# Hybrid S5, attention and MoE layer: the last expert blocks with a split up tile, a two-engine copy, the residual on TensorE and two engines at the end

## The chip, the cores and the metric

The kernel runs on one core of a Trainium2 chip. The metric is the device time of one execution, in microseconds, as the median of several runs. Engines are named as the profile names them: PE (TensorE), PEld (its weight loads), DVE (VectorE), ACT (ScalarE), POOL (GpSimd), SP (SyncE, which issues most DMAs).

## What is computed

One layer for 256 tokens of width 1024: a mixer (an S5 branch and differential attention, both gated), added to the input, and a mixture of 32 experts, four for each token, added again. Only the second part, and the residual h that it is added to, concern the change. Cut from the reference:

```python
h = h + mixed @ w_out[l]
hn = rms_norm(h, norm2_g[l])
h = h + moe_ffn(hn, w_router[l], b_router[l], w_up[l], b_up[l], w_down[l], b_down[l])

# moe_ffn, for the tokens xb that go to expert e:
hup = xb @ w_up[e] + b_up[e]                 # 1024 -> 2048
glu = jnp.minimum(hup[:, 0::2], SWIGLU_LIMIT)
lin = jnp.clip(hup[:, 1::2], -SWIGLU_LIMIT, SWIGLU_LIMIT)
act = glu * jax.nn.sigmoid(SWIGLU_ALPHA * glu) * (lin + 1.0)
y = act @ w_down[e] + b_down[e]              # 1024 -> 1024
out = out.at[row_tok].add(y * row_w)         # weighted sum over a token's experts
```

## The kernel before

All data is float32. After the mixer, the residual h lies in the tile hx (two token tiles t of 128 tokens, 1024 columns in two halves n). Then one expert block runs for each expert, with 64 token slots; here the blocks are 0 to last_b, and last_b is 31. Blocks 3 to last_b-3 run in a loop; the last three are written out one by one, last_b-2 and last_b as odd blocks (parity 1), last_b-1 as an even one.

In a block PE (expert_block, L1036) goes through four up tiles, each 256 rows of w_up, 2 MB: for each row r of a pair, each bank n and each half h one matmul of 64 output columns against 512 weights, into banks B[0] and B[1] (L1066). In the inner blocks the order of the tiles is 2, 0, 1, 3 (ORDER), in the last two blocks 2, 3, 0, 1 (ORDER_LAST). Behind them PE scatters the result of the block before (scatter, L1010) into the sums B[4] to B[7], one bank for each token tile and half, turns the selection for its own scatter (transposes through L619 into B[3]), and gathers and turns the rows of the next block. DVE and ACT meanwhile make the activations act_s from B[0] and B[1] (L1809 to L1817, L1367). PE turns act_s in four transposes into B[3] (L1094), ACT copies them to actT in one instruction (L1372), and PE multiplies them with two down tiles of 2 MB each (L1111) into B[3], which ACT copies to y_s (L1375) for the scatter in the next block.

The last block differs. It turns its selection between its second and third up tile (L1075 to L1077). It scatters the block before in two parts: token tile 0 ahead of the transposes of act_s, token tile 1 behind them, while ACT copies (L1084, L1098). Its last up tile (tile 1) and its second down tile come in two halves, each with a semaphore of its own (up_tail and dn_tail for the first). At the end PE scatters its own result (L1137), and DVE adds each of the four banks to hx (L1896), whereupon SP stores the quarter of the output (L510).

SP issues the weight loads in order, each as soon as PE is done with the tile that lay in the buffer (up_used, dn_used); up tiles 0 and 1 share one buffer each between the parities, tiles 2 and 3 and the down tiles have one for each parity. All weights go through one DMA queue, first in, first out.

Names in the code: up_in[parity][j] and dn_in count landed tiles, act and aT2_ps and aT2 stand for activations made, turned and copied, ysb for y_s copied, summed for a sum complete, fin for a quarter added, fin_out for a store landed. ident is the 128x128 identity.

Of the kernel before, what the change touches and what calls it, by code (L numbers as in the profile page):

```python
# [24 lines left out]
P = 128  # L25
# [35 lines left out]
 sig act aT2_ps aT2 ysb summed up_used dn_used bup_used dsel fin fin_out wr_in loop_z u_turn  # L61
 ahead_in up_tail dn_tail wg gated first_rows row_left row_right cT g1_in gate_ps out_ps rank routed o_read row_used up_half warm""".split()


def mixer_and_experts(nc, a, out):

    ctx = ExitStack()
    with ctx:
# [250 lines left out]
        def _(sp):  # L319
# [175 lines left out]
            sp.wait_ge(s["up_used"], UT * last_b - UT + ORDER_LAST.index(0) + 1)  # L495
            load_up_tile(last_b, last, 1, 0)
            sp.wait_ge(s["up_used"], UT * last_b - UT + ORDER_LAST.index(1) + 1)
            for r, arrived in enumerate((s["up_tail"], up_in[1][1])):
                sp.dma_start(up_w[1][1][:, r], w_up[bass.ds(last, 1), 2 * P:4 * P, :]
                             .rearrange("o (p r) (h n) -> r p (o h) n", r=2, h=2)[r]).then_inc(arrived, 16)  # L500
            sp.wait_ge(s["dn_used"], DT * last_b - 2 * DT + 1)
# [5 lines left out]
            for t in range(TT):  # L507
                for n in range(2):
                    sp.wait_ge(s["fin"], 2 * t + n + 1)
                    sp.dma_start(out[0, P * t:P * t + P, 512 * n:512 * n + 512],  # L510
                                 hx[:, t, 512 * n:512 * n + 512]).then_inc(s["fin_out"], 16)
            sp.wait_ge(s["fin_out"], 64)
# [95 lines left out]
        def _(pe):  # L608
# [426 lines left out]

            def expert_block(b, parity, first=False, ahead=False, next_to_last=False, last_block=False):  # L1036

                pe.wait_ge(s["xg"], 1 if first else b + 2)
                order = ORDER_0 if first else ORDER_LAST if last_block or next_to_last else ORDER
                for j in order:  # L1040
                    if first and j == 1:
                        pe.wait_ge(s["xg"], 2)
                    if last_block and j == order[-1]:
                        pass
                    elif j < SHARED:
                        if ahead and j == 0:
                            pe.wait_ge(s["ahead_in"], 80)
                        else:
# [8 lines left out]
                    if ahead and j == 0:  # L1057
                        rows = [ahead_row, rows[0]]
                    if last_block and j == order[-1]:
# [28 lines left out]
                if not last_block:  # L1088
# [4 lines left out]
                pe.wait_ge(s["swT"], b + 1)  # L1093
                transposes([(B[3][:, P * j:P * j + P], act_s[:, P * j:P * j + P]) for j in range(4)])\  # L1094
                    .then_inc(s["aT2_ps"], 1)
# [37 lines left out]
            expert_block(last_b - 2, 1)  # L1133
            expert_block(last_b - 1, 0, next_to_last=True)
# [6 lines left out]
        def _(act):  # L1141
# [220 lines left out]
            def expert_block(b, last_block=False):  # L1362
                if last_block:
                    selection_turned(b, swT_last)
                for n in range(2):
                    act.wait_ge(s["glu_sb"], 2 * b + n + 1)
                    act.activation(part(sig_t, n), part(glu_t, n), ACT.Sigmoid, scale=ALPHA).then_inc(s["sig"], 1)  # L1367
                if not last_block:
                    selection_turned(b, swT)
                    gathered_rows(b + 2)  # L1370
                act.wait_ge(s["aT2_ps"], b + 1)
                act.activation((actT_last if last_block else actT).rearrange("p a b c -> p (a b c)"), B[3][:, :], ACT.Copy)\  # L1372
                    .then_inc(s["aT2"], 1)
                act.wait_ge(s["dn_used"], DT * b + DT)
                act.activation(y_s, B[3][:, :], ACT.Copy).then_inc(s["ysb"], 1)  # L1375
# [7 lines left out]
            with act.Fori(1, last_b) as b:  # L1383
                expert_block(b)
            expert_block(last_b, last_block=True)


        @block.vector
        def _(dve):
# [500 lines left out]
            with dve.Fori(1, last_b) as b:  # L1890
                expert_block(b, entry(b), entry(b + 1))
            expert_block(last_b, entry(last_b), None)
            for t in range(TT):
# [27 lines left out]
```

## Time and profile before

| | us |
|---|---|
| median of 3 runs (1145.76 to 1146.14) | 1146.06 |
| span of the profiled execution, first to last instruction | 1142.5 |
| what lies around the span, by the difference | 3.6 |
| PE busy, of the span | 1095.7 (96%) |
| DVE, ACT, POOL busy | 298.4, 166.3, 34.1 |
| HBM read and written | 432.01 MB, 1.57 MB |

The page gives no second time for the profiled execution, so its span is set against the median. The granted TensorE clock is at its full level in all slices of the page. A group of PE records is listed with its start, its busy time and its count; an f32 matmul has two records, a transpose one. The busy time of a group goes to the modelled end of its last record, so it can overlap the start of the next group; intervals are therefore best taken from start to start. "[... <-X]" behind a row is idle time of the engine ahead of it and what ended that.

### The profile page before, as it was taken

The page shows a single profiled execution, that of the slowest core. Times are in us where ns is not written, and L with a number is a line of the kernel's source. Part 1 is how long each engine was busy: PE and PEld are TensorE (multiplying, and loading weights), DVE is VectorE, ACT ScalarE, POOL GpSimd, SP SyncE. Part 2 cuts the span into 40 slices and gives each one's busy share as a digit, 9 for nine tenths or more (in the row PEclk, how much of TensorE's full clock was granted, in tenths as well). Part 3 has the DMA queues.
Part 4 walks back from the last instruction along what each step waited for, and adds up shares of the span by engine and source line. Part 5 has one row for each costly group of instructions (what it writes and reads, how often), then busy time and mean ns, then how long its engine had stood idle before and what let it go on. Part 6 is the DMA issues. An engine that isn't in the chain of part 4 may idle for free.

```text
span 1142.5 us, 14277 instructions
## 1 busy us (share of the span) xinstructions
PE 1095.7 (96%) x5292; PEld 446.9 (39%) x5292; DVE 298.4 (26%) x804; ACT 166.3 (15%) x343; POOL 34.1 (3%) x51
## 2 busy tenths in 40 slices
PE   7999999999999999999999999999999999999997
PEld 4468887633333333333333333333333333333332
DVE  5987244242111111111111111111111111111111
ACT  3043440221111111111111111111111111111110
POOL 6020010000000000000000000000000000000000
PEclk9999999999999999999999999999999999999999
DMA  8734489999999999999999999999999999999996
GB/s 229 200 123 87 140 284 352 366 361 403 427 428 427 429 430 427 429 430 428 428 430 429 427 430 427 428 430 427 428 430 428 427 430 429 427 430 429 427 428 269
DMA packets 63578, 435.13 MB, mean 381 GB/s; under 512 B 19856, under 2 KB 28096, under 8 KB 38592
## 3 DMA queue, kind: packets, MB, share of 16 engines
q1 hardware_dynamic: 57776, 433.17, 92.6%
q0 software_dynamic: 608, 1.34, 0.6%
q10 hardware_dynamic: 5168, 0.27, 0.3%
q8 instruction: 17, 0.28, 0.1%
q14 instruction: 9, 0.07, 0.0%
HBM read 432.01 MB, written 1.57 MB: 380 GB/s over the span
## 4 chain that ended last, share of the span: by engine, by line
PE 58%; DMA 38%; DVE 2%; ACT 1%; issue 1%; SPq 0%; DVEq 0%; ACTq 0%
DMA arena<-in_w_up 38%; PE bank L1066 23%; PE bank L1111 9%; PE bank L635 5%; PE bank L673 4%; PE bank L619 3%; PE bank L1010 2%; PE bank L995 2%; PE bank L949 2%; PE bank L873 1%; PE bank L858 1%; PE bank L846 1%; DMA arena<-in_w_in 1%; PE bank L805 1%; PE bank L937 1%
## 5 line engine op out<-in xcount | busy, mean ns | idle before, releaser
L1066 PE MATMUL bank<-arena 128*64 128x512 f32 x2048 | 452.6, 594 | 30.2 <-DMA arena<-in_w_up 29.9
L1066 PEld LDWEIGHTS bank<-arena 128*64 128x64 f32 x2048 | 143.7, 137 | 331.8 <-issue 271.5
L1111 PE MATMUL bank<-arena 128*64 128x512 f32 x1024 | 226.8, 595 | 0.0
L1809 DVE TENSOR_SCALAR arena<-bank 128x256 f32<-128x256 f32 x64 | 27.2, 425 | 499.1 <-PE bank L1066 499.1
L1111 PEld LDWEIGHTS bank<-arena 128*64 128x64 f32 x1024 | 70.7, 137 | 133.9 <-issue 133.1
L1367 ACT ACTIVATE arena<-arena 128x256 f32<-128x256 f32 x64 | 26.6, 417 | 451.7 <-DVE arena L1810 451.7
L619 PEld LDWEIGHTS bank<-arena 128*128 128x128 f32 (+1 forms) x450 | 49.2, 143 | 89.6 <-issue 82.1
L619 PE MATMUL bank<-arena 128*128 128x128 f32 (+1 forms) x450 | 75.2, 290 | 8.9 <-DMA arena<-in_x 5.1
L1010 PE MATMUL bank<-arena 64*128 64x512 f32 x256 | 63.9, 616 | 0.7 <-ACT arena L1375 0.7
L995 PE MATMUL bank<-arena 128*64 128x512 f32 x248 | 60.1, 605 | 0.0
L1774 DVE TENSOR_SCALAR arena<-arena 128x128 f32 (+3 forms) x126 | 33.3, 327 | 92.7 <-issue 92.6
L673 PE MATMUL bank<-arena 128*128 128x256 f32 x256 | 57.0, 379 | 0.1
L1784 DVE TENSOR_TENSOR arena<-bank,arena 128x512 f32<-128x512 f32 x31 | 21.4, 692 | 136.0 <-PE bank L619 136.0
L635 PE MATMUL bank<-arena 128*128 128x512 f32 x128 | 55.6, 594 | 1.0 <-DMA arena<-in_w_in 1.0
L1375 ACT ACTIVATE arena<-bank 128x512 f32<-128x512 f32 x32 | 19.1, 597 | 256.6 <-PE bank L1111 256.6
L673 PEld LDWEIGHTS bank<-arena 128*128 128x128 f32 x256 | 48.2, 190 | 7.1 <-issue 0.8
L1010 PEld LDWEIGHTS bank<-arena 64*128 64x128 f32 x256 | 21.9, 186 | 41.5 <-issue 39.9
L635 PEld LDWEIGHTS bank<-arena 128*128 128x128 f32 x128 | 24.1, 190 | 30.5 <-issue 29.2
L873 PE MATMUL bank<-arena 32*64 32x512 f32 x256 | 34.8, 613 | 0.0
L1812 DVE SCALAR_TENSOR_TENSOR arena<-arena 128x256 f32<-128x256 f32 x64 | 27.2, 425 | 2.2
L1810 DVE TENSOR_SCALAR arena<-bank 128x256 f32<-128x256 f32 x64 | 26.5, 415 | 0.0
L1354 ACT ACTIVATE arena<-bank 128x512 f32<-128x512 f32 x31 | 18.5, 597 | 45.6 <-PE bank L995 45.6
(294 smaller groups left out, 517.0 us busy)
## 6 DMA issues: line engine op xcount, KB each, us to landing
arena<-in_w_up SPq DMA_DIRECT2D x125, 2048.0 KB, 25.5
arena<-in_w_down SPq DMA_DIRECT2D x63, 2048.0 KB, 26.8
arena<-in_w_in SPq DMA_DIRECT2D x16, 1024.0 KB, 6.0
arena<-in_w_up SPq DMA_DIRECT2D x5, 1024.0 KB, 6.4
arena<-in_w_out SPq DMA_DIRECT2D x4, 1024.0 KB, 7.8
arena<-in_w_proj_ssm SPq DMA_DIRECT2D x8, 256.0 KB, 5.8
arena<-in_w_proj_att SPq DMA_DIRECT2D x2, 1024.0 KB, 7.9
arena<-in_w_down SPq DMA_DIRECT2D x2, 1024.0 KB, 31.6
```

Source lines behind the costliest of these rows:

```text
L619: last = pe.transpose(dst, src, ident[0:src.shape[0], 0:src.shape[0]])
L635: last = pe.matmul(B[bank][:, :], tokens[:, 4 * (i % 2) + k, P * t:P * t + P], halves(i)[:, k, :], start=(i % 2 == 0 and k == 0), stop=(i ...
L673: last = pe.matmul(B[n % 2][:, 0:TOK], slot_of(i)[:, k, P * (n % 2):P * (n % 2) + P], xnT[:, k, :], start=(k == 0), stop=(k == KT - 1))
L873: last = pe.matmul(B[n][64 * h:64 * h + 64, :], bsel[rows, :], bup[rows, :], start=True, stop=False, skip_group_check=True)
L995: last = pe.matmul(B[2][64 * n:64 * n + 64, :], selg[:, t, :], hx[:, t, 512 * n:512 * n + 512], start=(t == 0), stop=(t == TT - 1), skip_g ...
L1010: product = pe.matmul(B[4 + 2 * t + n][:, :], turned[r, t, :], y_s[r, :], start=False, stop=last, skip_group_check=True)
L1066: last = pe.matmul(B[n][64 * h:64 * h + 64, :], xg[:, 2 * j + r, :], rows[r][2 * h + n], start=False, stop=(j == order[-1] and r == 1), sk ...
L1111: last = pe.matmul(B[3][64 * n:64 * n + 64, :], (actT_last if last_block else actT)[:, k % 4, k // 4, :], dn_w[parity][k // 4][:, k % 4, 5 ...
L1367: act.activation(part(sig_t, n), part(glu_t, n), ACT.Sigmoid, scale=ALPHA).then_inc(s["sig"], 1)
L1774: last = TS(dst[:, t, :].rearrange("p (d n) -> p d n", d=copies), iota[:, bass.ds(first, SLOTS)].unsqueeze(1).to_broadcast([P, copies, SLO ...
L1809: TS(part(glu_t, n), v[:, 0], LIMIT, None, ALU.min)
L1812: STT(part(lin_t, n), part(lin_t, n), 1.0, part(glu_t, n), ALU.add, ALU.mult)\
```

## The change

Four things are changed, all in the last three blocks and behind them.

1. The last block's third up tile (tile 0) is loaded in two halves, as its fourth tile was already, with a new semaphore up_near for the first half. PE waits for the half that it needs.
2. In the last block the transposes of act_s go two into B[3] and two into B[2]. ACT copies the first pair to actT_last and DVE the second.
3. The residual is added to the sums by PE, as a matmul of the identity with a half of hx: for token tile 0 in block last_b-2, behind its first and its second up tile (tiles 2 and 0), for token tile 1 in block last_b-1, behind its first two (tiles 2 and 3).
4. At the end DVE copies the left half of each token tile from its bank to hx, and SP stores it; ACT copies the right half, waits for its own copy and issues the store itself. DVE no longer adds.

```diff
+            def load_last_rows(j, first):
+                for r, arrived in enumerate((first, up_in[1][j])):
+                    sp.dma_start(up_w[1][j][:, r], w_up[bass.ds(last, 1), 2 * P * j:2 * P * (j + 1), :]
+                                 .rearrange("o (p r) (h n) -> r p (o h) n", r=2, h=2)[r]).then_inc(arrived, 16)
-            load_up_tile(last_b, last, 1, 0)
+            load_last_rows(0, s["up_near"])
             sp.wait_ge(s["up_used"], UT * last_b - UT + ORDER_LAST.index(1) + 1)
-            for r, arrived in enumerate((s["up_tail"], up_in[1][1])):
-                sp.dma_start(up_w[1][1][:, r], ...)
+            load_last_rows(1, s["up_tail"])
...
             for t in range(TT):
-                for n in range(2):
-                    sp.wait_ge(s["fin"], 2 * t + n + 1)
-                    sp.dma_start(out[0, P * t:P * t + P, 512 * n:512 * n + 512],
-                                 hx[:, t, 512 * n:512 * n + 512]).then_inc(s["fin_out"], 16)
+                sp.wait_ge(s["fin"], t + 1)
+                sp.dma_start(out[0, P * t:P * t + P, 0:512], hx[:, t, 0:512]).then_inc(s["fin_out"], 16)
...
+            def residual(t, n):
+                pe.matmul(B[4 + 2 * t + n][:, :], ident, hx[:, t, 512 * n:512 * n + 512], start=False, stop=False,
+                          skip_group_check=True)
...
-                    if last_block and j == order[-1]:
+                    if last_block and j in order[2:]:
                         by_bank = by_row
-                        pe.wait_ge(s["up_tail"], 16)
+                        pe.wait_ge(s["up_tail" if j == order[-1] else "up_near"], 16)
...
-                        if last_block and j == order[-1] and (r, n) == (1, 0):
+                        if last_block and j in order[2:] and (r, n) == (1, 0):
                             pe.wait_ge(up_in[parity][j], 16 * b + 16)
...
+                    if third_last and j in order[:2]:
+                        residual(0, order.index(j))
+                    if next_to_last and j in order[:2]:
+                        residual(1, order.index(j))
...
+                if last_block:
+                    for bank in range(2):
+                        transposes([(B[3 - bank][:, P * j:P * j + P],
+                                     act_s[:, P * (2 * bank + j):P * (2 * bank + j) + P]) for j in range(2)])\
+                            .then_inc(s["aT2_ps"], 1)
...
-                pe.wait_ge(s["aT2"], b + 1)
+                pe.wait_ge(s["aT2"], b + 2 if last_block else b + 1)
...
+                if last_block:
+                    act.activation(actT_last[:, 0:2].rearrange("p a b c -> p (a b c)"), B[3][:, 0:2 * P], ACT.Copy)\
+                        .then_inc(s["aT2"], 1)
...
+            for t in range(TT):
+                act.wait_ge(s["summed"], 2 * t + 2)
+                act.activation(hx[:, t, 512:], B[5 + 2 * t][:, :], ACT.Copy).then_inc(s["fin_right"], 1)
+                act.wait_ge(s["fin_right"], t + 1)
+                act.dma_start(out[0, P * t:P * t + P, 512:], hx[:, t, 512:]).then_inc(s["fin_out"], 16)
...
+            dve.wait_ge(s["aT2_ps"], fourth_last + 5)
+            dve.tensor_copy(actT_last[:, 2:4].rearrange("p a b c -> p (a b c)"), B[2][:, 0:2 * P])\
+                .then_inc(s["aT2"], 1)
             for t in range(TT):
-                for n in range(2):
-                    dve.wait_ge(s["summed"], 2 * t + n + 1)
-                    TTo(hx[:, t, 512 * n:512 * n + 512], hx[:, t, 512 * n:512 * n + 512],
-                        B[4 + 2 * t + n][:, :], ALU.add).then_inc(s["fin"], 1)
+                dve.wait_ge(s["summed"], 2 * t + 1)
+                dve.tensor_copy(hx[:, t, 0:512], B[4 + 2 * t][:, :]).then_inc(s["fin"], 1)
```

## Rows read from the trace of the kernel before

**Rows 1.** The page's head and its row of DMA share, 40 slices of the span.

```profile
span 1142.5 us, 14277 instructions
...
DMA  8734489999999999999999999999999999999996
```

**Rows 2.** The chain that ended last, from 1000 us: start, us, what.

```profile
1037.09 25.49 DMA arena<-in_w_up
...
1062.62 7.09 PE bank L1066 x32
...
1117.03 0.37 PE bank L619 x2
...
1128.39 7.04 PE bank L1111 x32
```

**Rows 3.** The timeline of PE, up tiles of block last_b-2: start, us, engine, what.

```profile
1053.54 3.60 PE L1066 MATMUL bank<-arena 128*64 128x512 f32 x16
1057.72 3.65 PE L1066 MATMUL bank<-arena 128*64 128x512 f32 x16 [0.58 <-DMA arena<-in_w_up]
1062.62 0.65 PE L1066 MATMUL bank<-arena 128*64 128x512 f32 x2 [1.25 <-DMA arena<-in_w_up]
```

**Rows 4.** The view of line 499, the last block's up tile 1 in halves.

```profile
L499 SPq DMA_DIRECT2D arena<-in_w_up x2: 333/333/333, 1097.0 to 1097.5; - x2
...
DMA to landing us min/median/max: 22.4/23.4/24.4
```

**Rows 5.** The timeline of PE, blocks last_b-1 and last_b.

```profile
1082.90 13.90 PE L1066 MATMUL bank<-arena 128*64 128x512 f32 x64
1096.74 1.99 PE L1010 MATMUL bank<-arena 64*128 64x512 f32 x8
...
1103.08 7.09 PE L1111 MATMUL bank<-arena 128*64 128x512 f32 x32
1110.00 7.04 PE L1066 MATMUL bank<-arena 128*64 128x512 f32 x32
...
1117.33 7.09 PE L1066 MATMUL bank<-arena 128*64 128x512 f32 x32
1124.35 1.13 PE L1010 MATMUL bank<-arena 64*128 64x512 f32 x4
```

**Rows 6.** The timeline of PE from 200 us, full 128x128 matmuls of 512 columns.

```profile
199.74 6.60 PE L949 MATMUL bank<-arena 128*128 128x512 f32 x15
```

**Rows 7.** Views of single lines: identity's load, DVE copy, DMA issue on ACT.

```profile
L979 PEld LDWEIGHTS bank<-arena x2: 192/192/192, 229.1 to 229.2; 128*128 128x128 f32 x2
...
L1824 DVE COPY arena<-bank x1: 425/425/425, 231.0 to 231.0; 128x256 f32<-128x256 f32 x1
...
L1156 ACTq DMA_DIRECT2D arena<-in_ssm_b_re x1: 380/380/380, 10.5 to 10.5; - x1
```

**Rows 8.** The timeline around the copy of the last block's turned activations.

```profile
1127.26 1.13 PE L1010 MATMUL bank<-arena 64*128 64x512 f32 x4
1127.37 0.60 ACT L1372 ACTIVATE arena<-bank 128x512 f32<-128x512 f32 x1 [1.43 <-PE bank L619]
```

**Rows 9.** The timeline from the last scatter to the last store's issue.

```profile
1136.11 1.99 PE L1010 MATMUL bank<-arena 64*128 64x512 f32 x8 [0.70 <-ACT arena L1375]
...
1137.26 2.48 DVE L1896 TENSOR_TENSOR arena<-arena,bank 128x512 f32<-128x512 f32 x4 [10.64 <-PE bank L1010]
1137.98 2.12 SPq L510 DMA_DIRECT2D out_y<-arena  x4
```

**Rows 10.** Windows at the end: stretch, length, five engines' busy us, PEclk, DMA share, GB/s.

```profile
1138.50:1139.00 0.50, 0.00 (x0) 0.00 (x0) 0.50 (x2) 0.00 (x0) 0.00 (x0) 1.00 0.29 111
1139.00:1141.50 2.50, 0.00 (x0) 0.00 (x0) 0.74 (x2) 0.00 (x0) 0.00 (x0) 1.00 1.03 384
1141.50:1142.00 0.50, 0.00 (x0) 0.00 (x0) 0.00 (x0) 0.00 (x0) 0.00 (x0) 0.96 0.19 66
```

**Rows 11.** The view of line 510, the four stores of the output.

```profile
DMA to landing us min/median/max: 2.1/2.2/2.3
```

More of the change, by code:

```diff
@@ L61 @@
  sig act aT2_ps aT2 ysb summed up_used dn_used bup_used dsel fin fin_out wr_in loop_z u_turn
- ahead_in up_tail dn_tail wg gated first_rows row_left row_right cT g1_in gate_ps out_ps rank routed o_read row_used up_half warm""".split()
+ ahead_in up_tail dn_tail wg gated first_rows row_left row_right cT g1_in gate_ps out_ps rank routed o_read row_used up_half warm up_near fin_right""".split()
 def mixer_and_experts(nc, a, out):
@@ L495, in _ @@
             sp.wait_ge(s["up_used"], UT * last_b - UT + ORDER_LAST.index(0) + 1)
-            load_up_tile(last_b, last, 1, 0)
+            def load_last_rows(j, first):
[3 more added lines that the diff above has]
+            load_last_rows(0, s["up_near"])
             sp.wait_ge(s["up_used"], UT * last_b - UT + ORDER_LAST.index(1) + 1)
-            for r, arrived in enumerate((s["up_tail"], up_in[1][1])):
-                sp.dma_start(up_w[1][1][:, r], w_up[bass.ds(last, 1), 2 * P:4 * P, :]
-                             .rearrange("o (p r) (h n) -> r p (o h) n", r=2, h=2)[r]).then_inc(arrived, 16)
+            load_last_rows(1, s["up_tail"])
             sp.wait_ge(s["dn_used"], DT * last_b - 2 * DT + 1)
@@ L1034, in weighted_biases, with expert_block @@
                                   start=True, stop=False, skip_group_check=True)
-            def expert_block(b, parity, first=False, ahead=False, next_to_last=False, last_block=False):
+            def residual(t, n):
+                pe.matmul(B[4 + 2 * t + n][:, :], ident, hx[:, t, 512 * n:512 * n + 512], start=False, stop=False,
+                          skip_group_check=True)
+            def expert_block(b, parity, first=False, ahead=False, third_last=False, next_to_last=False,
+                             last_block=False):
                 pe.wait_ge(s["xg"], 1 if first else b + 2)
@@ L1058, in expert_block @@
                         rows = [ahead_row, rows[0]]
-                    if last_block and j == order[-1]:
+                    if last_block and j in order[2:]:
                         by_bank = by_row
-                        pe.wait_ge(s["up_tail"], 16)
+                        pe.wait_ge(s["up_tail" if j == order[-1] else "up_near"], 16)
                     for r, n in (by_bank if j == order[-1] else by_row):
-                        if last_block and j == order[-1] and (r, n) == (1, 0):
+                        if last_block and j in order[2:] and (r, n) == (1, 0):
                             pe.wait_ge(up_in[parity][j], 16 * b + 16)
@@ L1093, in expert_block @@
                 pe.wait_ge(s["swT"], b + 1)
-                transposes([(B[3][:, P * j:P * j + P], act_s[:, P * j:P * j + P]) for j in range(4)])\
-                    .then_inc(s["aT2_ps"], 1)
+                if last_block:
[3 more added lines that the diff above has]
+                            .then_inc(s["aT2_ps"], 1)
+                else:
+                    transposes([(B[3][:, P * j:P * j + P], act_s[:, P * j:P * j + P]) for j in range(4)])\
+                        .then_inc(s["aT2_ps"], 1)
                 if last_block:
@@ L1132, in _ @@
                 expert_block(b + 1, 0)
-            expert_block(last_b - 2, 1)
+            expert_block(last_b - 2, 1, third_last=True)
             expert_block(last_b - 1, 0, next_to_last=True)
@@ L1371, in expert_block @@
                 act.wait_ge(s["aT2_ps"], b + 1)
-                act.activation((actT_last if last_block else actT).rearrange("p a b c -> p (a b c)"), B[3][:, :], ACT.Copy)\
-                    .then_inc(s["aT2"], 1)
+                if last_block:
+                    act.activation(actT_last[:, 0:2].rearrange("p a b c -> p (a b c)"), B[3][:, 0:2 * P], ACT.Copy)\
+                        .then_inc(s["aT2"], 1)
+                else:
+                    act.activation(actT.rearrange("p a b c -> p (a b c)"), B[3][:, :], ACT.Copy)\
+                        .then_inc(s["aT2"], 1)
                 act.wait_ge(s["dn_used"], DT * b + DT)
@@ L1892, in _ @@
             expert_block(last_b, entry(last_b), None)
+            dve.wait_ge(s["aT2_ps"], fourth_last + 5)
+            dve.tensor_copy(actT_last[:, 2:4].rearrange("p a b c -> p (a b c)"), B[2][:, 0:2 * P])\
+                .then_inc(s["aT2"], 1)
             for t in range(TT):
-                for n in range(2):
-                    dve.wait_ge(s["summed"], 2 * t + n + 1)
-                    TTo(hx[:, t, 512 * n:512 * n + 512], hx[:, t, 512 * n:512 * n + 512],
-                        B[4 + 2 * t + n][:, :], ALU.add).then_inc(s["fin"], 1)
+                dve.wait_ge(s["summed"], 2 * t + 1)
+                dve.tensor_copy(hx[:, t, 0:512], B[4 + 2 * t][:, :]).then_inc(s["fin"], 1)
 _INS = ["x", "norm1_g", "w_in", "b_gate", "ssm_a_re", "ssm_a_im", "ssm_log_dt", "ssm_b_re", "ssm_b_im",
```

## The prediction

> **What bounds the kernel now.** I read the page first: a span of 1142.5 us, with the DMA engines full in nearly every slice while the experts' weights stream in [rows 1], and PE busy for 96% of it (the table above). Two resources are close to full, and the question is which of them sets the end in the last three blocks, where the change lies. The chain of waits answers that [rows 2]. Up to 1062.58 it runs through the DMA queue: in block last_b-2 PE waits 0.58 us for up tile 0 and 1.25 us for up tile 1 [rows 3]. From 1062.62 on the chain is PE work piece after piece, without a wait for a transfer, through last_b-1 and the up tiles of the last block, then a short stretch on DVE and the down product, which also follows on PE's own work, and the adds and stores behind it.
>
> Three facts follow from this. Whatever PE does more between 1062.62 and the end moves the end by its full length. Whatever it does more inside the two waits of last_b-2 is free up to their size. And an earlier transfer after 1062.62 gains nothing, as PE waits for none. The last of these is close, so it needs its slack. The two halves of up tile 1 of the last block are issued at 1097.0 and 1097.5 and land 22.4 and 24.4 us later [rows 4], at 1119.4 and 1121.9. PE starts tile 0 at 1117.33 [rows 5]; with 0.429 us for each matmul (below) tile 1's first row is reached at 1120.8 and its second at 1122.5, which leaves 0.6 us there. PE is behind the stream, not in front of it, and by little.
>
> **The residual on PE: the only large term.** Four matmuls are added, with the 128x128 identity against 512 columns of hx. The same form stands in the trace: 15 records of line 949 take 6.60 us [rows 6], of which some 0.17 is the drain of the last one (the down product from 1103.08 is busy for 7.09 us, but its successor starts at 1110.00, 6.92 later [rows 5]). So 6.43 / 15 = 0.429 us each, and an f32 matmul has two records: 0.857 us of streaming. To this comes the change of form, from 64-column up matmuls to a full one and back. The trace has this too, since the last block turns its selection (two 128x128 transposes) between two up tiles. There the up stage takes 1110.00 to 1124.35, 14.35 us; in last_b-1, with nothing between, 1082.90 to 1096.74, 13.84 us [rows 5]. The insertion costs 0.51 us, 0.37 of it in the chain's own piece for the transposes [rows 2]. Two records of 128 columns stream 2 x 0.429 / 4 = 0.21 us, and 0.30 is left for leaving and returning. One residual in a run of up tiles is thus 0.857 + 0.30 = 1.16 us; the bounds are 0.86 (the change of form hidden) and 1.46 (it costs double, because two 192-ns loads of the identity [rows 7] stand in the open).
>
> In last_b-1 the two residuals (t = 1) stand behind tiles 2 and 3, where PE has no wait: +2.31 us (1.7 to 2.9). In last_b-2 the two (t = 0) stand behind tile 2 and tile 0, in front of the two waits. Tile 2 starts at 1053.54 [rows 3]; eight matmuls take 3.43, the residual 1.16, so tile 0 starts at 1058.13, not 1057.72; again 3.43 + 1.16, and tile 1 can start at 1062.72, not 1062.62. Some 0.1 us spills (0 to 0.4), and 2.2 of 2.3 us are hidden by the waits. Tile 0's buffer is free 0.4 us later, and its next load is issued that much later; the loads wait over 20 us in the queue [rows 2, 4], so the stream has no gap. The same holds for up tile 0 of the last block, whose issue moves with PE. Sum on PE: **+2.4 us** at the last scatter.
>
> **Tile 0 in halves.** One more issue on SP, 0.33 us [rows 4], while SP then waits for PE anyway; half the tile arrives some 2.5 us sooner, and the whole not later (tile 1's halves, 1 MB each, land 2.5 us apart [rows 4], 420 GB/s, which delays the stream by 0.1 us at most). PE does not wait for tile 0 at 1117.33, and will come there 2.4 us later: 0 gained, and the two extra waits are met. If PE stood at the tile's edge, the gain would be the wait that it now has, which is none.
>
> **Turned activations on two engines.** Now ACT copies 512 columns from 1127.37 to 1127.97, while PE runs scatter(tokens=(1,)) from 1127.26 on, for 1.13 us [rows 8]; the down product follows at 1128.39 in the chain [rows 2], directly behind the scatter. The copy is hidden already, with some 0.4 us to spare. After: ACT copies 256 columns, in less than these 0.60 us, and DVE the other 256 (0.425 us [rows 7]), DVE starting when ACT started before, done near 1127.8 on the old clock. 0 gained; behind DVE's new wait only the final copies are queued, 8 us later. Without the scatter as cover it would gain some 0.2 us.
>
> **The end.** Count from the last scatter's start, T = 1136.11. Now DVE starts its first add at T+1.15, does four in 2.48 us, each followed by a 256 KB store on SP's queue; the four issues fill 1137.98 to 1140.10, each some 0.33 long as in [rows 4], so the last begins at T+3.66 [rows 9]. After: the first copies start at T+1.15 on both engines, since both products of a token tile end together (two products, four records, take 1.13 us in [rows 8]); DVE's takes about as long as the add (a copy of 256 columns takes 0.425 us [rows 7]; twice that, 0.85, is an upper end for 512, and the add's share of 2.48 / 4 = 0.62 [rows 9] the lower), ACT's 0.60 [rows 8]. ACT's second copy waits behind its own DMA issue, 0.38 us [rows 7], and ends near T+2.85. So the last store would be issued at about T+2.9, 0.76 us sooner.
>
> The stores' own time speaks against taking that as the gain. The first is issued at 1137.98, bytes move from about 1138.9, and from 1139.00 to 1141.50 the DMA share is 1.03 at 384 GB/s, ending at about 1141.6 [rows 10]. Four stores are 1.05 MB, 2.7 us at that rate: the engines are full from the first byte to the last, so the end follows the first store, not the last. The first store comes from ACT, 0.08 us sooner than DVE's. I take 0.15 us gained, between 0.76 (the chain of copies is the bound) and -0.2 (ACT's queue, unused since the start, begins later than SP's).
>
> The Trainium skill ("DMA: Bandwidth & Descriptors", section "Issuing engines are not separate DMA queues") says that transfers from different issuing engines run on the same 16 DMA engines and interleave. By it the second queue gains only issue time, and the sum would be 1148.4 with nothing gained at the end; by the copies alone it would be 1147.7. The trace agrees as far as one queue can show it, by that share of 1.03 [rows 10].
>
> **Sum.** The median of the runs is 1146.06, the profiled span 1142.5; 3.6 us lie around the span and are not touched. +2.31 +0.1 -0.15 = +2.26: **1148.3 us**, 0.197% slower. A change of 0.2% (2.3 us) is about what a measurement of this kernel can tell from no change; the forecast lies just inside that bound.
>
> **Rivals.** (1) The copies are the bound at the end and stores overlap better from two queues: -0.76 in place of -0.15, 1147.7. For it: the last add ends only 2 us before the last bytes; against it: the full DMA engines. (2) Slower by over 0.2%: the stores give back nothing, because ACT's first store starts no sooner than DVE's on a queue that has been idle, and the order of the bytes is the same: 1146.06 + 2.41 = 1148.5, and more if a residual's change of form costs over 0.30 us (each 0.1 adds 0.2). It decides as soon as less than 0.1 us comes back. (3) The residuals are hidden, because in runs without a profile the stream lags PE and PE waits in the last block too: then the 2.3 us are taken out of waits, and tile 0 in halves counts: 1146.0. The slack of 0.6 us speaks for how near it is, the absence of any such wait against it. (4) Even with free residuals, 0.76 at the end and 0.2 at the turned activations the kernel would gain 1 us, 0.1%: no mechanism here reaches 2.3 us faster.
>
> **How the numbers follow.** The forecast, within 0.3 us: 0.45, of which 0.27 lies inside 0.2%. Rival 1: 0.18. Rival 2: 0.27. Rival 3: 0.08. Anything faster by over 0.2%: 0.02. So faster 0.02, same 0.27 + 0.18 + 0.08 = 0.53, slower 0.18 + 0.27 = 0.45. The range takes in rival 1 with the lower bound of a residual's cost (1147.2) and rival 2 with 0.5 us on top (1149.0); rival 3 is left out.
>
> **What would show it.** Right: in last_b-1 the up stage takes 16.1 us, not 13.84; in last_b-2 PE's waits ahead of tiles 0 and 1 are nearly gone and tile 1 starts at 1062.6 to 1062.8; the last scatter starts 2.4 us later; the down product of the last block starts right behind the scatter; the DMA share stays near 1 from first to last stored byte. Wrong: a wait for a transfer in the last two blocks; residuals of under 1 us or over 1.3; stores at well over 384 GB/s; ACT's first store landing much later than the 2.2 us of SP's [rows 11].

## The result and the profile after

| | median, us | lowest to highest, us | runs |
|---|---|---|---|
| before | 1146.1 | 1145.29 to 1147.0 | 6 |
| after | 1149.76 | 1147.6 to 1150.69 | 6 |

The ratio is 1.0027, with an interval of 1.0015 to 1.0038: slower, and outside the forecast's range of 1147.2 to 1149.0. Two questions follow. What do the changed lines cost, and why is the median 3.7 us up where 2.3 were forecast?

The profiled execution of after has a span of 1145.8 us and took 1147.6 us, the lowest of the six.

**The changed blocks.** The timeline of PE in after; the columns are those of [rows 3, 5], line 1075 is the up product (1066 before) and line 1041 the residual.

```profile
1034.06 7.09 PE L1075 MATMUL bank<-arena 128*64 128x512 f32 x32 [1.24 <-DMA arena<-in_w_up]
...
1057.87 1.12 PE L1041 MATMUL bank<-arena 128*128 128x512 f32 x2
1058.93 3.65 PE L1075 MATMUL bank<-arena 128*64 128x512 f32 x16
1062.51 1.12 PE L1041 MATMUL bank<-arena 128*128 128x512 f32 x2
1063.57 7.09 PE L1075 MATMUL bank<-arena 128*64 128x512 f32 x32
...
1083.85 3.60 PE L1075 MATMUL bank<-arena 128*64 128x512 f32 x16
1087.38 1.12 PE L1041 MATMUL bank<-arena 128*128 128x512 f32 x2
1088.44 3.65 PE L1075 MATMUL bank<-arena 128*64 128x512 f32 x16
1092.02 1.12 PE L1041 MATMUL bank<-arena 128*128 128x512 f32 x2
1093.08 7.09 PE L1075 MATMUL bank<-arena 128*64 128x512 f32 x32
1100.10 1.99 PE L1013 MATMUL bank<-arena 64*128 64x512 f32 x8
```

The up stage of last_b-1 takes 1083.85 to 1100.10, 16.25 us, against 13.84 before [rows 5]: +2.41 for two residuals, 1.2 each. In last_b-2 both waits of [rows 3] are gone from the rows: PE arrives at tile 0 and tile 1 when the weights are there, and the two residuals stand in the place of the waits.

To separate what arises here from what arises elsewhere, three marks serve in every run below. A is the start of the up product behind PE's last wait for an up tile in block last_b-3, ahead of the changed blocks (1034.06 above). T is the start of the last scatter. S is the span. A in the first profile of before, from its timeline of PE (T is in [rows 9]):

```profile
1033.26 7.09 PE L1066 MATMUL bank<-arena 128*64 128x512 f32 x32 [1.25 <-DMA arena<-in_w_up]
```

| | A | T | S | T - A | S - T |
|---|---|---|---|---|---|
| before | 1033.26 | 1136.11 | 1142.5 | 102.85 | 6.39 |
| after | 1034.06 | 1139.46 | 1145.8 | 105.40 | 6.34 |

Between A and T the changed kernel takes 2.55 us more, from T on 0.05 less. The other 0.80 of the 3.3 us between the two spans are there before any changed instruction has run.

**The turned activations and the end.** The timeline of PE, ACT and DVE in after, from the last block's transposes on; line 1392 is ACT's half of the turned copy, 1922 DVE's.

```profile
1130.04 0.66 PE L622 MATMUL bank<-arena 128*128 128x128 f32 x4 [1.20 <-DVE arena L1845]
1130.51 0.38 ACT L1392 ACTIVATE arena<-bank 128x256 f32<-128x256 f32 x1 [1.21 <-PE bank L622]
1130.62 1.13 PE L1013 MATMUL bank<-arena 64*128 64x512 f32 x4
1130.73 0.43 DVE L1922 COPY arena<-bank 128x256 f32<-128x256 f32 x1 [0.75 <-PE bank L622]
1131.68 7.09 PE L1130 MATMUL bank<-arena 128*64 128x512 f32 x32
1139.46 1.99 PE L1013 MATMUL bank<-arena 64*128 64x512 f32 x8 [0.70 <-ACT arena L1398]
1140.62 0.69 DVE L1926 COPY arena<-bank 128x512 f32<-128x512 f32 x1 [9.47 <-PE bank L1013]
1140.67 0.60 ACT L1411 ACTIVATE arena<-bank 128x512 f32<-128x512 f32 x1 [1.25 <-PE bank L1013]
1141.29 0.38 ACTq L1413 DMA_DIRECT2D out_y<-arena  x1
...
1142.35 0.36 ACTq L1413 DMA_DIRECT2D out_y<-arena  x1
```

The two half copies end by 1131.16, and the down product starts at 1131.68, directly behind the scatter that began at 1130.62. The wait ahead of it is zero, as it was. At the end the first store is issued at T + 1.83 (T + 1.87 before [rows 9]) and the last at T + 2.89 (T + 3.66 before, by the forecast's reading of [rows 9]): the last issue begins 0.77 us sooner, and the end comes only 0.05 sooner. The windows of after, as in [rows 10], show why:

```profile
1142.00:1142.50 0.50, 0.00 (x0) 0.00 (x0) 0.17 (x1) 0.32 (x1) 0.00 (x0) 1.00 0.61 233
1142.50:1144.50 2.00, 0.00 (x0) 0.00 (x0) 0.00 (x0) 0.00 (x0) 0.00 (x0) 1.00 1.03 381
```

A DMA share of 1.03 at 381 GB/s with two queues, 384 with one [rows 10]: the second queue adds no rate. With four stores under way at once each takes longer, against 2.1 to 2.3 before [rows 11]; the view of the stores in after:

```profile
DMA to landing us min/median/max: 2.7/2.8/3.1
```

The forecast named ACT's first store landing much later as a sign against it. All four land later, the two of SP as well (2.8 and 2.9 us), while the DMA share stands at 1.03; so this is no delay of ACT's queue alone.

### The profile page after: what moved, and what is told of

It is laid out like the page before. It is cut to its first block, busy times and chain, and to the rows that moved or that the text cites. A ratio compares the mean times of both kernels' runs of the same rounds, so it can differ in the third digit from the quotient of the medians.

```text
span 1145.8 us, 14298 instructions
## 1 busy us (share of the span) xinstructions
PE 1100.7 (96%) x5300; PEld 447.8 (39%) x5300; DVE 298.0 (26%) x803; ACT 167.3 (15%) x345; POOL 34.1 (3%) x51
## 4 chain that ended last, share of the span: by engine, by line
PE 54%; DMA 37%; DVE 6%; SPq 2%; issue 1%; ACT 1%; ACTq 0%; DVEq 0%
DMA arena<-in_w_up 35%; PE bank L1075 24%; PE bank L1130 10%; PE bank L1013 3%; PE bank L622 2%; PE bank L998 2%; PE bank L676 2%; PE bank L952 2%; SPq L351 2%; PE bank L876 1%; DMA arena<-in_w_in 1%; PE bank L861 1%; PE bank L849 1%; PE bank L638 1%; PE bank L808 1%
```

## The experiments

Two theories stand against each other at first. **Theory A**: the changed blocks cost what the profile shows, 2.4 to 2.6 us, all of it the residuals, and the rest of the 3.7 us is a scatter between executions that the few runs of before did not show. **Theory B**: the rest is a cost of the change as well, in the halves, the second queue, or the stream of weights. (Theory C and rival D, in the expectations of later runs, are about the scatter itself.)

### The change again, the residuals alone, the change without them

The changed kernel unchanged, beside before:

> The changed kernel once more, beside before on the same chip. Theory A (PE pays for two residuals in block last_b-1 and a spill, +2.5 us, and whatever else the first comparison showed is scatter in the stages ahead of the change): 2.2 to 2.8 us over before. Theory B (a part of the change has a further cost of its own of about 1 us, above all the stores on ACT's queue): 3.2 to 4 us over before.

The residuals alone: before, with the residual matmuls as in the change, and at the end plain copies on DVE in place of its adds:

```diff
-    TTo(hx[:, t, 512 * n:512 * n + 512], hx[:, t, 512 * n:512 * n + 512],
-        B[4 + 2 * t + n][:, :], ALU.add).then_inc(s["fin"], 1)
+    dve.tensor_copy(hx[:, t, 512 * n:512 * n + 512], B[4 + 2 * t + n][:, :]).then_inc(s["fin"], 1)
```

> Before with one part of the change: the four residual matmuls on PE where the change has them; DVE copies the four quarters in place of adding, SP stores all four. Theory A: 2.4 to 2.7 us over before. Theory B (the further cost lies with ACT's stores): 2.4 to 2.7 as well, so about 1 us below the changed kernel.

The change without the residuals; tile 0's halves and the copy on two engines stay, the end is that of before:

```diff
...
-                    if third_last and j in order[:2]:
-                        residual(0, order.index(j))
-                    if next_to_last and j in order[:2]:
-                        residual(1, order.index(j))
...
```

> Before with the two other parts: up tile 0 of the last block in halves, and the turned activations of the last block copied by ACT and DVE; residual and stores as before. Theory A: within 0.3 us of before, since PE waits for neither. Theory B with the cost here: about 1 us over before.

| | median, us | ratio to before | A | T - A | S - T |
|---|---|---|---|---|---|
| before (33 runs) | 1147.31 | 1 | | | |
| after_again | 1149.68 | 1.0019 [1.0010, 1.0028] | 1036.43 | 105.41 | 6.36 |
| residual_only | 1149.78 | 1.0023 [1.0014, 1.0032] | 1036.92 | 105.41 | 6.37 |
| halves_turned | 1147.22 | 0.9996 [0.9987, 1.0005] | 1036.70 | 102.85 | 6.35 |

The rows of A and T in residual_only, then in halves_turned:

```profile
1036.92 7.09 PE L1072 MATMUL bank<-arena 128*64 128x512 f32 x32 [1.24 <-DMA arena<-in_w_up]
...
1142.33 1.99 PE L1010 MATMUL bank<-arena 64*128 64x512 f32 x8 [0.70 <-ACT arena L1385]
```

```profile
1036.70 7.09 PE L1077 MATMUL bank<-arena 128*64 128x512 f32 x32 [1.24 <-DMA arena<-in_w_up]
...
1139.55 1.99 PE L1015 MATMUL bank<-arena 64*128 64x512 f32 x8 [0.70 <-ACT arena L1396]
```

The residuals alone cost all of it, and without them the kernel is before again, in T - A to the hundredth. Tile 0 in halves, the split copy and the two queues at the end are worth nothing that a run shows: with one queue and DVE's copies alone S - T is 6.37, with both 6.36. Theory B falls for these parts. The medians of after_again and before differ by 2.37 us, close to the 2.55 - 0.05 of the marks. And before itself has moved: 33 runs lie between 1144.74 and 1148.93, with a median 1.25 us above the three runs on which the forecast stood. A is at 1036.4 to 1036.9 in all three kernels, 2.4 us or more later than in the first two profiles, whatever the kernel.

### One residual pair moved, and why it was not free

Token tile 1's two residuals are moved from last_b-1, where PE has no wait, to block 2, where the stream of weights was thought to leave room:

```diff
-                    if next_to_last and j in order[:2]:
+                    if third and j in order[:2]:
                         residual(1, order.index(j))
...
-            expert_block(2, 0)
+            expert_block(2, 0, third=True)
```

> The changed kernel, but the residual of token tile 1 stands behind the first two up tiles of block 2 instead of block last_b-1; PE is ahead of nothing there that the later waits for up tiles (1.8 us in each block from 485 us on) would not take up. Theory A: 2.4 us faster than the changed kernel, 0 to 0.3 over before. Theory B: also 2.4 faster than the changed kernel, but 0.8 to 1.5 over before.

1148.51 us, 1.0008 [0.9999, 1.0017]: 1.17 us below after_again where both theories expected 2.4, and 1.20 above before where theory A expected at most 0.3. T - A is 102.99, 2.42 less than in after_again: the cost has left the last blocks, as forecast. But A is 1038.16, 1.46 later than in halves_turned, so only part comes back. The windows of both kernels around block 2, of moved first, of halves_turned second, say where it went (columns as in [rows 10]):

```profile
292.00:322.00 30.00, 30.00 (x138) 9.78 (x136) 4.94 (x14) 2.99 (x6) 0.00 (x0) 1.00 1.00 415
```

```profile
292.00:322.00 30.00, 30.00 (x146) 10.23 (x144) 4.93 (x14) 2.99 (x6) 0.00 (x0) 1.00 1.01 428
```

PE is busy throughout in both. With the residuals in it, PE frees its weight buffers later: SP's next four issues of up tiles end at 307.76 in moved and at 305.50 in halves_turned. The stream runs at 415 instead of 428 GB/s; 13 / 428 of 30 us is 0.91 us of transfer that is not made up, since the later blocks wait for the stream. That accounts for 0.91 of the 1.46. The other 0.55 was not traced, and scatter can make as much: A of the other late profiles lies between 1036.43 and 1037.43. So work on PE was costly there too, by way of the DMA queue, by some 1.2 us in the medians; this rests on one pair of profiles and on a ratio whose interval takes in no change at all.

### What an inserted residual consists of

The forecast split a residual into 0.857 us of streaming and 0.30 for the change of form. In the first test each of token tile 1's residual matmuls is issued twice, directly behind one another (it is then added twice):

```diff
+                for _ in range(2 if t else 1):
                     pe.matmul(B[4 + 2 * t + n][:, :], ident, hx[:, t, 512 * n:512 * n + 512], start=False, stop=False,
                               skip_group_check=True)
```

> The changed kernel with each of the two residual matmuls of block last_b-1 issued twice, back to back (the residual of token tile 1 is added twice). From the last wait for an up tile (block last_b-3, tile 1) to the last scatter's start the changed kernel takes 105.40 us. If a residual costs streaming (0.857 us) plus one change of form for each insertion (0.3): 105.40 + 2 x 0.857 = 107.1 us. If each matmul pays for itself alone (1.2): 107.8 us.

In the second, both residuals of token tile 1 stand behind the turning of the selection, whose transposes have their form:

```diff
-                    if next_to_last and j in order[:2]:
-                        residual(1, order.index(j))
...
                     turn_selection(b)
+                    if next_to_last:
+                        residual(1, 0)
+                        residual(1, 1)
```

> The changed kernel with the two residuals of block last_b-1 moved behind that block's turn_selection, two transposes of the same 128x128 form. If the cost beside streaming is the change of form, which is paid there already: 2 x 0.857 = 1.71 us in place of 2.41, so 104.7 us from the wait in block last_b-3 to the last scatter's start (the changed kernel: 105.40). If each residual has a fixed cost of its own: 105.4.

The timeline of PE in doubled:

```profile
1089.79 1.98 PE L1042 MATMUL bank<-arena 128*128 128x512 f32 x4
1091.70 3.65 PE L1076 MATMUL bank<-arena 128*64 128x512 f32 x16
```

The timeline of PE in beside_transposes; line 998 is the gather, whose tiles are again 128x64:

```profile
1102.36 0.44 PE L622 MATMUL bank<-arena 128*128 128x128 f32 x2
1102.63 1.88 PE L1041 MATMUL bank<-arena 128*128 128x512 f32 x4
1104.45 1.94 PE L998 MATMUL bank<-arena 128*64 128x512 f32 x8
```

In doubled the inserted piece grows from 1.06 (1087.38 to 1088.44 in after) to 1.91, so the second matmul costs 0.85; T - A is 107.12, 1.71 more than in after_again for two more matmuls, 0.855 each. In beside_transposes T - A is 104.71, 0.70 less than in after_again: both insertions share one change of form that was there already, and 0.35 us is saved on each. From the start of the transposes to the gather it takes 2.09 us (1102.36 to 1104.45), against 0.37 without residuals (1098.65 to 1099.02 in before): 1.72 more for two, 0.86 each, which is streaming alone. So the change of form is a cost of its own, paid once per insertion, and it measures 0.35 us where the forecast had 0.30. The Trainium skill ("TensorEngine Tiling (Array Packing)", section "Key Properties") says that a change of the tiling mode drains TensorE. The trace agrees: PE's load of the identity begins at 1087.38 in after, with the residual itself, where within one form a load runs ahead of its matmul (1083.42 for the up matmul that starts at 1083.85); leaving and returning take those 0.35 us. How much of them is the emptying and how much the weight load that stands behind it was not separated. Each of the two kernels has one time, 1151.73 and 1149.7 us, and the scatter between executions is as large as the effect; the marks decide here.

### What sets the end

The stores of token tile 0 are left out, so that half the bytes are written; the copies stay as they are:

```diff
-                sp.dma_start(out[0, P * t:P * t + P, 0:512], hx[:, t, 0:512]).then_inc(s["fin_out"], 16)
+                if t:
+                    sp.dma_start(out[0, P * t:P * t + P, 0:512], hx[:, t, 0:512]).then_inc(s["fin_out"], 16)
...
-                act.dma_start(out[0, P * t:P * t + P, 512:], hx[:, t, 512:]).then_inc(s["fin_out"], 16)
+                if t:
+                    act.dma_start(out[0, P * t:P * t + P, 512:], hx[:, t, 512:]).then_inc(s["fin_out"], 16)
```

> The changed kernel without the two stores of token tile 0 (that half of the output is not written); all copies stay. From the last scatter's start to the end of the span the changed kernel takes 6.35 us. If the 1.05 MB of stores set the end (2.7 us from the first byte on): the two stores left are issued at 2.75 and 2.9 us, their 0.52 MB take 1.36 us, and the stretch shrinks to 5.9 to 6.0 us. If the copies set the end: 6.35 us as before.

The timeline of ACT's and SP's queues in fewer_stores, and a window of the same run behind it:

```profile
1144.76 0.39 ACTq L1415 DMA_DIRECT2D out_y<-arena  x1
1144.80 0.36 SPq L515 DMA_DIRECT2D out_y<-arena  x1
```

```profile
1145.50:1147.00 1.50, 0.00 (x0) 0.00 (x0) 0.00 (x0) 0.00 (x0) 0.00 (x0) 1.00 0.91 341
```

S - T falls from 6.36 to 5.99. The last store is issued at T + 2.79, 0.10 us sooner than in after, but the end comes 0.37 us sooner. The copies are the same, so if they set the end, no more than those 0.10 us would come back. The bytes queued ahead of the last store set it, but by little: with half of them gone the copies and the last store's own time are the bound, 0.35 us below after. The one execution took 1149.77 us.

### Where the scatter between executions arises

A moves by up to 4 us from one execution of a kernel to another, and most of the move is there early. The start of PE shows it. First after, then before_look, which is before unchanged in another execution, each with PE's timeline and a timeline of PE's weight loads (PEld); "issue" means that nothing in the profile holds the engine up.

> The kernel before once more, for its profile on this chip. From the wait for up tile 1 of block last_b-3 to the last scatter's start: 102.85 us as in the first profile, whatever happened ahead of it. If PE's pace at the start is what moved the later profiles by 3 us, the first weight loads of line 635 come 0.85 us apart here too, and that wait ends at 1036.4 to 1036.9 us, not 1033.3; if it is a thing of the changed kernels, 0.43 us apart and 1033.3.

```profile
4.63 1.94 PE L622 MATMUL bank<-arena 128*128 128x128 f32 x8 [4.63 <-DMA arena<-in_x]
6.78 1.97 PE L622 MATMUL bank<-arena 128*128 128x128 f32 x8 [0.21 <-DMA arena<-in_x]
...
10.16 0.19 PEld L638 LDWEIGHTS bank<-arena 128*128 128x128 f32 x1 [0.24 <-issue]
10.59 0.19 PEld L638 LDWEIGHTS bank<-arena 128*128 128x128 f32 x1 [0.24 <-issue]
```

```profile
4.54 1.94 PE L619 MATMUL bank<-arena 128*128 128x128 f32 x8 [4.54 <-DMA arena<-in_x]
7.23 1.97 PE L619 MATMUL bank<-arena 128*128 128x128 f32 x8 [0.76 <-DMA arena<-in_x]
...
11.11 0.34 PEld L635 LDWEIGHTS bank<-arena 128*128 128x128 f32 x1 [0.52 <-issue]
11.96 0.34 PEld L635 LDWEIGHTS bank<-arena 128*128 128x128 f32 x1 [0.52 <-issue]
```

The first weight loads of the 512-column products come 0.43 us apart in the one and 0.85 in the other: twice the time for the same instruction. From the first of these loads to the next group of loads it takes 3.63 us in after (9.62 to 13.25) and 6.10 in before_look (10.09 to 16.19), 2.5 us more. In that second execution A is 1037.43, against 1033.26 in the first profile of the same kernel, with T - A 102.85 in both. So T - A and the slow loads came as expected, and A was 0.5 later than expected; 2.5 of its 4.2 us are explained by the loads, the rest was not traced. The first profiles of before and after were both of the quick kind, as were best, before_warm and after_warm below, with A from 1033.26 to 1034.44. The profiles of after_again, moved, residual_only, halves_turned, doubled, fewer_stores and beside_transposes were of the slow kind, some with the last loads already quick, with A from 1036.43 to 1036.92, and 1038.16 in moved. uncovered_one begins slow and turns quick halfway, and its A lies between, at 1035.67. In the windows over this stretch the granted clock reads 1.00 in both kinds, the higher of TensorE's two levels (2.4 GHz), so the rows do not show a clock behind it. The lower level (1.2 GHz) would double these times too; a clock that was lower without this column showing it stays an open rival. Of after first, then of before_look:

```profile
9.00:17.00 8.00, 7.35 (x20) 3.39 (x21) 4.49 (x17) 1.69 (x3) 4.41 (x3) 1.00 1.16 322
```

```profile
9.00:17.00 8.00, 7.08 (x14) 3.00 (x14) 2.83 (x10) 1.77 (x4) 4.39 (x3) 1.00 1.14 323
```

What differs ahead of it is a wait of PE for the second tile of x: 0.21 us in after and 0.36 in the first before, 0.56 to 0.86 in the others without filling. The order fits, but two quick profiles without filling are few, and what makes that wait long or short was not traced. To test whether PE's idle time at the start is the cause, it is filled with matmuls of the identity whose result nobody reads, in before and in after:

```diff
+            def warm_up(n):
+                for _ in range(n):
+                    pe.matmul(B[6][:, 0:P], ident, ident, start=True, stop=True, skip_group_check=True)
+
+            warm_up(6)
...
+                warm_up(2)
```

> Before, with ten identity matmuls into an unused bank in PE's first idle time (six ahead of the first transposes of x, two behind each token tile). In the profiles of before and after the first seven weight loads of line 635 come 0.43 us apart, in the profiles of the four runs on the second chip 0.85 us apart, and everything behind is some 3 us later. Theory C (executions differ by PE's pace in its first 7 us, and that is the scatter): all executions get the quick form, the time falls 1 to 3 us below before and its runs lie closer together. Rival D (the scatter comes from the transfers at the start): the same time as before within 0.5 us, and the same scatter.

> The changed kernel with the same ten matmuls at the start. Theory C: 1 to 3 us below the changed kernel, and 2.4 to 2.6 us over before_warm, now with little scatter. Rival D: as the changed kernel, about 2.4 us over before.

The timeline of PE and of its weight loads in before_warm:

```profile
1.87 2.93 PE L627 MATMUL bank<-arena 128*128 128x128 f32 x12 [1.87 <-POOL arena L529]
4.59 1.92 PE L619 MATMUL bank<-arena 128*128 128x128 f32 x8
...
7.13 1.10 PE L619 MATMUL bank<-arena 128*128 128x128 f32 x8
...
10.52 0.19 PEld L643 LDWEIGHTS bank<-arena 128*128 128x128 f32 x1 [0.24 <-issue]
10.95 0.19 PEld L643 LDWEIGHTS bank<-arena 128*128 128x128 f32 x1 [0.24 <-issue]
```

Eight transposes of x take 1.92 us from 4.59 on and the next eight 1.10 from 7.13 on, where before_look takes 1.97 for its second eight: with PE kept busy the pace rises before the 512-column products begin, and these start with loads 0.43 us apart. (In after, with the short wait, the second eight take 1.97 as well, and the loads are quick all the same.)

before_warm: 1145.48 us, 0.9987 [0.9978, 0.9996] of a before of 1147.03. after_warm: 1147.94 us, 1.0008 [0.9999, 1.0017] of the same. The warm kernels scatter less (standard deviation 0.42 and 0.45 us, against 0.73 of the 21 runs of before beside them), as theory C had it; rival D, the same time and the same scatter, falls as it was put, though the wait that the filling covers is itself one for a transfer. Between the two warm kernels lies 2.46 us. That is the cost of the change: +2.5 from the marks, +2.46 here, +2.37 without the filling.

The marks of the two warm profiles stand further apart: T - A is 102.94 in before_warm, 0.09 more than in before, and 106.00 in after_warm, 0.6 more than in after_again. In before_warm PE reaches tile 0 of the last block 0.1 us ahead of its weights (1118.14 to 1118.61 from the turning to the tile, 0.47 instead of 0.37). In after_warm one transfer of an up tile takes 26.22 us in the chain of waits, where [rows 2] have 25.49, and PE waited 0.52 us ahead of last_b-2's tile 1. With the residuals in it last_b-2 has no wait left that would absorb a late transfer. This is one execution; how often it happens was not measured.

### A version that beats both

If the residual costs PE 2.5 us, and the split copy is hidden by a scatter of 1.13 us, the scatter can be moved ahead instead. First that alone, in before: both token tiles' scatter ahead of the last block's transposes, which uncovers the copy of the turned activations:

```diff
                 elif last_block:
-                    scatter(tokens=(0,))
+                    scatter()
...
-                if last_block:
-                    scatter(tokens=(1,))
...
```

> Before with scatter(tokens=(1,)) of the last block moved ahead of the transposes, where PE waits 1.2 us for the activations; ACT alone copies the turned activations, now without cover. The down product can start when the copy ends, 0.31 us sooner: 102.54 us from the wait in block last_b-3 to the last scatter (before: 102.85). If the copy was not hidden behind that scatter, but the scatter behind the copy: no gain.

Then with the two-engine copy of the change (its lines on ACT, DVE and the transposes are those of the change) and the filled start; the residual stays on DVE and the stores on SP:

```diff
+            warm_up(6)
...
-                    scatter(tokens=(0,))
+                    scatter()
...
-                pe.wait_ge(s["aT2"], b + 1)
+                pe.wait_ge(s["aT2"], b + 2 if last_block else b + 1)
...
```

> The ten identity matmuls at the start, the early scatter of uncovered_one, and the turned activations copied by ACT and DVE as in the change; residual added by DVE and stored by SP as in before. By the profile of after the two copies end 1.16 us behind the transposes' start, against 1.64 for the scatter in before: 102.41 us from the wait in block last_b-3 to the last scatter, 0.13 below uncovered_one. In time: 1.5 us below before by the start (as before_warm) and 0.4 more, 1.5 to 2.5 us in all.

The timelines of uncovered_one, then of best, from the transposes on:

```profile
1129.11 0.65 PE L619 MATMUL bank<-arena 128*128 128x128 f32 x4 [0.34 <-DVE arena L1815]
1130.45 7.09 PE L1109 MATMUL bank<-arena 128*64 128x512 f32 x32 [0.69 <-ACT arena L1370]
```

```profile
1126.90 0.66 PE L619 MATMUL bank<-arena 128*128 128x128 f32 x4 [0.34 <-DVE arena L1833]
1127.60 0.42 DVE L1910 COPY arena<-bank 128x256 f32<-128x256 f32 x1 [0.75 <-PE bank L619]
1128.08 7.09 PE L1123 MATMUL bank<-arena 128*64 128x512 f32 x32 [0.52 <-DVE arena L1910]
```

In uncovered_one PE waits 0.69 us for the copy, but only 0.34 for the transposes' input, where after waits 1.20 and before as well: T - A is 102.56, 0.29 below before. The copy on two engines shortens the 0.69 to 0.52, and T - A to 102.38: worth 0.17 us once nothing covers it, and nothing as it stands in the change. best takes 1144.97 us (11 runs, 1144.01 to 1146.55), 0.9981 [0.9972, 0.999] of a before of 1147.26: 2.3 us faster, most of it from the filled start (1.55 in before_warm). uncovered_one has one time, 1146.36 us, and its 0.29 rests on the marks of one profile.

## Why the prediction was wrong

**The base.** This is the step that failed: in the forecast's sum the median of 1146.06 us stands without an uncertainty. It came from three runs that agreed within 0.4 us, and 3.6 us were taken to lie around the span of 1142.5. In every later run 1.7 to 1.8 us lie around it (1147.6 - 1145.8 in after, 1150.01 - 1148.2 in after_again). By this estimate the profiled execution of before was one of about 1144.3 us, 1.5 quicker than the quickest of the listed runs. The two numbers did not belong together, and the gap was a sign of the scatter. In three later comparisons the medians of before were 1147.31, 1147.03 and 1147.26 (33, 21 and 15 runs), and the 33 runs lay between 1144.74 and 1148.93. The range had bounds for the terms of the change, and none for the executions. On a base of 1147.2 the same sum gives 1149.5, and after measured 1149.76 and 1149.68.

Why the first comparison had before so low stays open. Four of its six runs lie at or under 1146.14, and only 8 of the 69 later ones; independent scatter would seldom give that, and after showed no such shift. The later comparisons ran on chips 14, 9 and 4; on which the first ran is not recorded, and a before that differs with the chip was not tested.

**The residuals.** The mechanism was right, the term slightly small: T - A grew by 2.55 where 2.41 was forecast. Of this, 2.41 arise in last_b-1, where 2.31 was forecast (1.2 for each residual instead of 1.16), and 0.15 in last_b-2, where the forecast had 0.1: from A to the start of tile 1 before takes 29.36 us and after 29.51. That 2.2 us would vanish in last_b-2's two waits came out. doubled and beside_transposes confirm the split into 0.857 of streaming and a cost of the form, with 0.35 for the form instead of 0.30.

**Tile 0 in halves, and the copy on two engines.** Nothing gained from either, as forecast: halves_turned has the T - A of before, and uncovered_one and best show that the copy is worth 0.17 us without its cover (some 0.2 in the forecast). For tile 0 it was near: before_warm, where the tile comes whole, waits 0.1 us for it.

**The end.** Bound by the bytes, as forecast; fewer_stores shows it. Rival 1 falls with S - T, which is 0.05 shorter in the first pair and not 0.76. The 0.15 us were too much: S - T is 6.32 to 6.39 in the kernels with before's end, and 6.34 to 6.41 in those with the change's, so a gain can't be told from none. Rival 2, that the stores give nothing back and a residual's change of form costs over 0.30, is what the marks show; its 1148.5 stood on the same base and failed with it. (The 1148.4 that the forecast gives for no gain at the end is the same sum as this 1148.5, rounded otherwise.)

**Rival 3**, that the residuals vanish in waits, is out: in the profiles read here PE waits for no transfer in the last two blocks, apart from the 0.1 us in before_warm.

## What to carry to other kernels

Subtract the profiled span from the listed times before building on either: if what lies around it isn't what other profiles show, the profiled execution is not one of the listed ones, and the range needs a term for the scatter between executions. Judge a small edit by two marks around it in the trace (here T - A, equal to 0.01 us in two profiles of before whose spans differ by 4 us, and in two of after) and not by the span; but look for a late transfer between the marks, which made 0.6 us in after_warm. Work that is free on one engine can still cost on another that sets the end: adds on DVE that lay in the shadow of the stores became 2.5 us on PE.

## What was not expected of the hardware

- PE's first 512-column weight loads come 0.43 or 0.85 us apart, in different executions of one kernel, with the granted clock at 1.00 in the rows of both. The loads make 2.5 us, and A lies 2 to 4 us later in the slow profiles than in the quick ones (moved left out). Matmuls that fill PE's idle time from 1.87 us on took 1.55 us from the median (1147.03 to 1145.48), and the three profiles with them are of the quick kind. What in the idle time decides it was not settled, nor whether filling removes it always: the runs of best still have a standard deviation of 0.76 us.
- Two residuals on PE in block 2, some 800 us ahead of the end, went with a stream of 415 instead of 428 GB/s over 30 us, and were not free although that block lies far ahead of the part that PE bounds.
- One store queue or two, the output left at 384 and 381 GB/s.
- One 128x128 matmul of 512 columns between matmuls of 128x64 tiles costs 1.2 us: 0.86 of streaming and 0.35 for the change of form. Right behind transposes of its own form it costs 0.86.
